# First expert's gate weight split before routing, and the second tile's x turned between gate and up

**Profiler page.** The page is one execution under the profiler, slowest core; times in us unless marked ns, Lnnn a source line. Parts: engine busy times, 40 slices in busy tenths (PEclk is TensorE's granted clock), DMA queues, the critical chain, the costliest instruction groups (busy, mean ns, idle before and its releaser), DMA issues.

```text
span 775.8 us, 9948 instructions
## 1 busy us (share of the span) xinstructions
PE 709.9 (92%) x3694; PEld 564.7 (73%) x3694; DVE 518.1 (67%) x655; ACT 401.4 (52%) x488; POOL 172.3 (22%) x107
## 2 busy tenths in 40 slices
PE   3889999999999999999999899999999999999800
PEld 3567677777888788888888577888888888888600
DVE  2635653802545445887128799999999999999537
ACT  4432225223645636323225278777777777777323
POOL 0003233333223132359640100000011000000040
PEclk9999999999999999999998799999999999999965
DMA  9992677758415522575803599999999999994163
GB/s 314 298 284 75 183 235 241 244 161 233 123 28 207 146 82 70 202 221 201 325 0 123 187 419 378 374 405 389 393 410 393 395 405 388 388 392 168 74 230 122
DMA packets 79615, 192.22 MB, mean 248 GB/s; under 512 B 14350, under 2 KB 55574, under 8 KB 73436
## 3 DMA queue, kind: packets, MB, share of 16 engines
q1 hardware_dynamic: 72196, 169.86, 62.1%
q0 software_dynamic: 4272, 11.31, 4.0%
q10 hardware_dynamic: 3112, 10.59, 3.4%
HBM read 179.10 MB, written 16.83 MB: 253 GB/s over the span
## 4 chain that ended last, share of the span: by engine, by line
PE 67%; DVE 11%; issue 10%; ACT 5%; SPq 4%; DMA 2%; POOLq 0%; POOL 0%; DVEq 0%; ACTq 0%
PE psum L819 53%; PE psum L903 2%; ACT xbuf L1443 2%; SPq L671 2%; ACT xbuf L1451 2%; PE psum L1224 2%; PE psum L936 2%; SPq L638 2%; PE psum L1077 1%; DVE moe_low L2241 1%; PE psum L889 1%; DVE xbuf L1874 1%; DVE stat L1879 1%; DMA slot<-ada_w 1%; PE psum L1100 1%
## 5 line engine op out<-in xcount | busy, mean ns | idle before, releaser
L2354 POOL TENSOR_TENSOR low_ring<-front_ring,high_ring 128x1024 fp32r<-128x1024 f32 x49 | 119.4, 2440 | 262.1 <-ACT high_ring L1348 262.1
L1348 ACT ACTIVATE high_ring<-front_ring 128x1024 fp32r<-128x1024 f32 x51 | 53.9, 1056 | 172.7 <-PE psum L819 121.0
L2241 DVE TENSOR_TENSOR moe_low<-front_ring,half_high 128x2048 fp32r<-128x2048 f32 x48 | 109.3, 2290 | 12.5 <-ACT half_high L1532 12.2
L819 PE MATMUL psum<-h_low,high_ring 128*128 128x512 f32 x288 | 107.2, 390 | 0.0
L819 PE MATMUL psum<-half_high,xsT_low 128*128 128x512 f32 x256 | 102.1, 399 | 2.7 <-DVE moe_low L2241 1.4
L819 PE MATMUL psum<-half_high,xsT_high 128*128 128x512 f32 x256 | 100.3, 392 | 0.0
L819 PE MATMUL psum<-moe_low,xsT_high 128*128 128x512 f32 x256 | 100.2, 391 | 0.0
L1532 ACT ACTIVATE half_high<-front_ring 128x2048 fp32r<-128x2048 f32 x48 | 91.7, 1916 | 12.0 <-PE psum L819 9.8
L819 PE MATMUL psum<-h_high,low_ring 128*128 128x512 f32 x224 | 91.2, 407 | 1.2 <-DVE low_ring L1742 1.2
L819 PE MATMUL psum<-h_high,high_ring 128*128 128x512 f32 x224 | 87.4, 390 | 0.0
L2241 DVE TENSOR_TENSOR moe_low<-slots,half_high 128x2048 fp32r<-128x2048 f32 x32 | 73.1, 2287 | 1.0 <-ACT half_high L1532 0.9
(11 more groups left out here) (314 smaller groups left out, 1277.4 us busy)
## 6 DMA issues: line engine op xcount, KB each, us to landing
front_ring<-w_down SPq DMA_DIRECT2D x16, 2048.0 KB, 10.6
front_ring<-w_in SPq DMA_DIRECT2D x34, 512.0 KB, 6.1
xbuf<-ada_w SPq DMA_DIRECT2D x32, 512.0 KB, 4.4
slot<-w_gate SPq DMA_DIRECT2D x8, 2048.0 KB, 10.4
front_ring<-w_up SPq DMA_DIRECT2D x8, 2048.0 KB, 10.4
slots<-w_up SPq DMA_DIRECT2D x8, 2048.0 KB, 10.8
slots<-w_gate SPq DMA_DIRECT2D x8, 2048.0 KB, 10.2
y_rows<-inout ACTq DMA_DIRECT2D x16, 512.0 KB, 10.6
```

Of the source, the lines that this page charges most:

```text
L819: mm = pe.matmul(out, lhs(a, k), rhs(b, k), start=(start and k == 0 and a == 1), stop=(stop and k == count - 1 and (a, b) == (0, 0)))
L1348: act.activation(dst, src.rearrange("p (k n) -> p k n", k=KD), ACT.Copy).then_inc(high_ready, 1)
L2241: dve.tensor_tensor(low_of(slot, h), half_of(slot, h), half_high[place].bitcast(F32), ALU.subtract).then_inc(low_dve, 1)
L2354: pool.tensor_tensor(low, src, high.bitcast(F32), ALU.subtract).then_inc(low_ready, 1)
```

**Old kernel.**

| | before |
|---|---|
| time, median of 3 | 775.98 us (774.87 to 776.4) |
| span of the profiled execution | 775.8 us |
| PE busy | 709.9 us (92%) |
| DVE busy | 518.1 us (67%) |
| ACT busy | 401.4 us (52%) |
| POOL busy | 172.3 us (22%) |
| chain that ended last | PE 67%, DVE 11%, issue 10%, ACT 5% |

**Task.**

```python
def hier_moe(h, rg_w, rg_b, re_w, re_b, w_gate, w_up, w_down):      # t: 512 tokens of 1024, 16 experts
    grp = jnp.argmax(g_logits, axis=-1)                              # top-1 group
    top_v, top_i = lax.top_k(e_in_grp, TOP_K)                        # top-2 experts in it
    for e in range(N_EXPERTS):
        he = jax.nn.silu(t @ w_gate[e]) * (t @ w_up[e])              # 1024 -> 512
        out = out + dense_w[:, e:e + 1] * (he @ w_down[e])           # 512 -> 1024

x = x + g1 * (merged @ w_out)
h2 = rms_norm(x, norm2_g) * (1 + sc2) + sh2
x = x + g2 * hier_moe(h2, ...)
```

**Modification.** ScalarE copies the first gate weight's two halves to `early_high`, which lies in slot 5 (the second down weight's place), the first ahead of its work on the residual tiles and the second after tile 1; GpSimd subtracts. ScalarE and VectorE no longer split that weight after routing, and the next halves move up. The second down weight and the gate rows load later, the first down weight earlier. TensorE turns the second tile's x between gate and up of the first. `hot_place` moves to another buffer.

```diff
+        early_high = placed_over("early_high", "front_ring", 0, [P, 8, COLS])
-        hot_place = placed_over("hot_place", "hm", 0, [P, 2 * TT, P])[:, :, :]
+        hot_place = placed_over("hot_place", "oT", 0, [P, 2 * TT, P])[:, :, :]
...
             load_in(1, 1, GATE)
-            sp.wait_ge(xs_landed[1], 16)
-            for q in range(2):
-                load_down(q, q)
-            sp.wait_ge(hm_ready, TT)
-            spread_rows(3, g2b, gate2_landed)
+            load_down(0, 0)
...
             load_in(2, 0, GATE)
+            load_down(1, 1)
+            sp.wait_ge(hm_ready, TT)
+            spread_rows(3, g2b, gate2_landed)
...
             expand(None, 0, GATE, True)
+            turn_x(1, 1)
             expand(None, 0, UP)
-            turn_x(1, 1)
...
+            def early_high_half(h):
+                act.activation(early_high[:, 4 * h:4 * h + 4, :], half_of(0, h), ACT.Copy).then_inc(half_split, 1)
+
+            act.wait_ge(moe_landed[0], 16)
+            act.wait_ge(low_ready, len(SPLITS) - len(FIRST_PIECES))
+            early_high_half(0)
             for t in range(TT):
                 x1_square(t)
                 empty_x1(t, 0)
                 empty_x1(t, 1)
+                if t == 1:
+                    early_high_half(1)
...
-            act.wait_ge(h2_dve, TT)
-            for h in range(2):
-                high_half(None, h, GATE, h, 1 if h == 0 else None)
-            act.wait_ge(xT_full, 1)
-            empty_x()
-            wait_emptied(act, "ids")
             act.wait_ge(h2_stored, 16 * TT)
             act.wait_ge(zeros_stored, 16)
             high_half(None, 2, UP, 0, 1)
-            wait_full(act, "ids_more")
+            wait_full(act, "logit3")
             high_half(None, 3, UP, 1)
+            act.wait_ge(h2_dve, TT)
+            for h in range(2):
+                high_half(None, h, 3 + GATE, h, 1 if h == 0 else None)
+            act.wait_ge(xT_full, 1)
+            empty_x()
             act.wait_ge(half_used, first_count(GATE, 1) + 1)
             silu(0)
-            high_of(1, 1, GATE, 0, 1)
-            high_of(1, 1, GATE, 1, None)
...
-            low_half(0, 0, GATE, 0)
+            low_half(2, 2, UP, 0)
             split_x(0)
-            low_half(1, 1, GATE, 1)
+            low_half(3, 3, UP, 1)
             number_tiles()
-            low_half(2, 2, UP, 0)
-            low_half(3, 3, UP, 1)
+            low_of_tile(1, 1, GATE, 0)
             weigh_choices()
-            low_of_tile(1, 1, GATE, 0)
+            low_of_tile(1, 1, GATE, 1)
             gated(0, 0, first_count(UP, 1))
             split_x(1)
-            low_of_tile(1, 1, GATE, 1)
...
             pool.memset(xs, 0.0).then_inc(xs_cleared, 1)
+            for h in range(2):
+
+                pool.wait_ge(half_split, h + 1)
+                pool.tensor_tensor(low_of(0, h), half_of(0, h), early_high[:, 4 * h:4 * h + 4, :].bitcast(F32),
+                                   ALU.subtract).then_inc(early_low, 1)
```

More of the change, by code:

```diff
@@ L506, in hybrid_layer @@
         low_dve = sem("low_dve")
+        early_low = sem("early_low")
         half_used = sem("half_used")
@@ L1227, in wait_low @@
             def wait_low(s, part, h):
-                pe.wait_ge(low_dve, (first_count(part, h) if s is None else half_count(s, part, h)) + 1)
+                if s is None and part == GATE:
+                    pe.wait_ge(early_low, h + 1)
+                else:
+                    pe.wait_ge(low_dve, (first_count(part, h) if s is None else half_count(s, part, h)) + -1)
             def expand(s, q, part, by_half=False):
@@ L1237, in expand @@
                     n = first_count(part, h) if s is None else half_place(q == 1, part, h)
-                    w = [half_high[n], low_of(3 * q + part, h)]
+                    w = [half_high[n] if s is not None or part == UP else early_high[:, 4 * h:4 * h + 4, :],
+                         low_of(3 * q + part, h)]
                     mm = split_product((bank_gate, bank_up)[part], lambda a, k: xsT[a][:, 4 * h + k, :],
@@ L1297, in _ @@
             for h in range(2):
-                pe.wait_ge(low_dve, last_pair * 12 + (11 + h))
+                pe.wait_ge(low_dve, last_pair * 12 + (9 + h))
                 n = (2 + h) % 4
```

**After the run.** The kernel now needs 1.0% more time.

The changed kernel takes 783.62 us, median of four runs (781.14 to 784.84), beside 775.90 us for the kernel before. The ratio is 1.0101, 95% interval 1.0082 to 1.012: slower by 6.4 to 9.3 us. The profiled execution has a span of 782.9 us, 7.1 us more than before. Both profiled executions were long ones of their kernel: the other three of the changed kernel had spans of 779.3 to 782.2 us, and 21 later executions of the kernel before had 771.2 to 775.3 us, median 773.8, where its profile has 775.8. So tenths of a microsecond between the two profiles say little.

The account below looks back on a forecast made before the run. VectorE was taken to bound the kernel up to the last residual sum, TensorE from the first expert on. 776.0 - 2.2 (experts) + 6.1 (GpSimd's subtractions) = 779.9 us; predicted 780.0 us, range 777.3 to 783.5.

Parts of the forecast that it names:

- GpSimd holds VectorE: Before the last residual sum: VectorE's tensor_tensor between SBUF tiles, 0.69 us otherwise, waits until 0.55 us after GpSimd's subtraction.
- the second hold: Tile 1's h2 addition at 415.46 us: GpSimd's second subtraction, following ScalarE's gap at 413.9, delays it by 2.8 us.
- The price of the holds: Ahead of the last residual sum: two GpSimd subtractions, estimated at 4.5 us each, add 6.1 us on the critical path.
- The first hold: Residual addition at 404.76 us: waits for GpSimd's first subtraction, about 403.6 to 408.1, costing 3.3 us.
- The gain at the experts: Start of the experts: closed pauses, an earlier-emptied second x and a shorter start after a stop save 2.2 us.
- both pauses on VectorE's low halves: First expert, before up and at 468.68 us: pauses of 0.85 and 0.53 us should close.
- The three parts that the prediction names: Start of the experts: two pauses close, 0.85 and 0.53 us; ScalarE empties the second tile's x about 0.9 us sooner.
- the shorter start after a stop: TensorE at the start of the experts: counted within the 2.2 us saved, without a size of its own.
- a longer pause of TensorE: TensorE: a longer pause can add a little time through its clock; no size given.
- The other side: Whole kernel: GpSimd waits or its subtractions slip between VectorE's operations, leaving only the gain, 773.8 us; faster by over 0.2%: 0.13.
- ScalarE's copies and the earlier down weight: Copies fit ScalarE's gaps; the first down weight loads ahead of the gathers in an idle stretch, costing nothing.

**Why the prediction was right in its direction and short in its size.**

The main cause of the slowdown is that each of GpSimd's two new subtractions holds a VectorE operation that reads both operands from SBUF, on the chain of the residual sums, to 0.55 or 0.56 us past the end of GpSimd's instruction. Two additions of 0.69 us took 4.23 and 4.59 us, and the residual sums 24.5 us instead of 17.0. With the two subtractions given to VectorE after the router, and the rest of the change kept, they took 17.0 us again and the kernel 776.2 us, against 783.6 with the change and 775.7 before.

**GpSimd holds VectorE: right in kind.** It was read off two operations of the kernel before, of 2.77 and 2.89 us, that ended 0.55 us after GpSimd's. The runs agree, and say which operations were held: with the additions written as scalar_tensor_tensor nothing was gained (783.1 us, again 4.23 us); with one of their operands in PSUM they ran in 0.69 us beside a whole subtraction and the kernel took 779.7 us; with GpSimd's work in four pieces each no addition was held longer than 0.26 us and no operation longer than 0.95 us, and it took 778.6 us. The prediction had laid the hold on tensor_tensor between SBUF tiles. The form made no difference (4.23 us in both), and that is where the price of the second hold went wrong.

**The price of the holds: 6.1 us said, 7.4 us measured.**
- The first hold was put at 3.3 us and was 3.54. GpSimd's subtraction took 4.78 us, not the estimated 4.5.
- The second was put at 2.8 us, on the addition of h2 at 415.46 us (tile 1), and cost 3.90. The step that failed: the prediction named only tensor_tensor as held, and passed over the operation just ahead of that addition, which reads two tiles from SBUF as well. In the kernel before it is

```profile
414.14 1.29 DVE L2066 SCALAR_TENSOR_TENSOR rot_pT<-xbuf,small,mqk 128x1024 f32<-128x1024 f32 x1
```

With the residual additions reading one operand from PSUM there is no first hold, and ScalarE's second copy stays in its old gap (411.48 to 413.39 us). There the second subtraction, from 413.47 us, held this very operation, for 3.85 us. In the changed kernel the first hold had moved both engines, so the second subtraction (417.03) met another operation, tile 2's last residual addition (417.53), with 4.03 us still to run. The shift changed which operation was held, and hardly the price. Each hold cost about what was left of the GpSimd instruction when VectorE arrived (3.54 us of 3.68 left, 3.90 of 4.03), and both times that was most of it.

**The gain at the experts: 2.2 us said, 2.09 us measured in its place, and nothing to be seen of it in the whole time.** From the first to the third turn of x it is there, and both pauses on VectorE's low halves closed. (The three parts that the prediction names, 0.85, 0.53 and 0.9 us, come to 2.28. For the shorter start after a stop it gives no size: in the kernel before, the first matmul behind these two pauses took 0.50 and 0.51 us, most others of its shape 0.39 or 0.40. That a longer pause of TensorE adds time through its clock, no run shows: TensorE stood 0.62 us ahead of gate in the changed kernel as in the kernel before, and the granted clock over gate was 1.00 in both.) But between the last residual addition and the end only 1.1 us of it is left (355.1 us against 356.2): 0.66 us more passed ahead of the first turn (23.50 us against 22.84) and 0.33 us behind the third (304.38 against 304.05).
- Ahead of the first turn, TensorE's four transposes took 1.09 us instead of 0.63 and the logits' matmuls 6.65 instead of 6.46, with the granted clock at 0.50 in 426 to 432 us. The change isn't shown to be the reason. With no hold at all (VectorE doing the subtractions) they took 1.09 and 6.65 us too, and 1.05 and 6.66 in a kernel that is the same as the one before up to this point, with the turn alone moved. The profiled execution of the kernel before was the odd one: all six others took 1.05 to 1.09 and 6.65 or 6.66 us.
- In the whole time: take from each median what its residual sums lasted beyond 17.0 us. That leaves 776.2 us for the changed kernel, 775.3 with the other form of the addition, 775.8 with an operand in PSUM and 775.0 with GpSimd in pieces, beside 775.9, 775.7, 775.5 and 775.5 for the kernel before. This is an estimate: the sums are read from one profile each, and by the intervals of the times each difference can be off by some 1.5 us. All four lie between 0.4 us gained and 0.3 lost, not at 2.2 gained. Where the rest of the 2.09 us goes is open.

**The forecast, 780.0 us with 777.3 to 783.5, missed by 0.1 us at its upper end.** It put 3.9 us on the kernel before, and the medians are 7.7 us apart: 1.3 us more for the holds, and 2.5 us because, by the estimate above, the gain of 2.2 doesn't appear in the whole time. In the two profiles, 7.1 us apart, the 3.2 us beyond the forecast are 1.3 us of the holds, 1.1 us of the smaller gain, and 0.8 us from the stretch ahead of the change. There the work is the same in all these kernels, and the first residual multiplication came anywhere from 401.04 to 403.36 us in the profiled executions; the range had no room for that.

**The other side, 773.8 us if GpSimd's work cost nothing,** did not come about even without the holds: the kernel with these subtractions on VectorE took 776.2 us. There VectorE was at them until 443.60 us and x waited for it: TensorE stood 1.68 us ahead of gate instead of 0.62, and ran gate in 7.33 us instead of 5.73 at a granted clock of 0.77. The two come to 2.7 us, more than the 2.1 us saved at the start of the experts.

**ScalarE's copies and the earlier down weight cost nothing, as was said,** as far as the residual sums go: the run with the subtractions on VectorE had both, and these sums took 17.0 us as before. What the moved loads do further on no run separates.

**What to carry to other kernels.**

Here the idle GpSimd was no free place for two subtractions while VectorE was on the critical path: they cost the residual sums 7.4 us. Look at what VectorE does in such a window. In the changed kernel and in those with the other form and with an operand in PSUM, the first operation to start there that reads two SBUF tiles, a tensor_tensor or a scalar_tensor_tensor, was held with 3.67 to 4.44 us of the GpSimd instruction left, and lost 3.54 to 4.24 us. An estimate that charges it with what is left comes to within 0.2 us of that. Two ways out were tried. With one operand of the additions in PSUM the first hold was gone, and the residual sums lasted 20.9 us instead of 24.5; with GpSimd's instruction in four pieces they lasted 20.6 us, which halved the loss. When a delay is added early, shift all engines by it to see what the second one meets; here that changed the operation, and its price by less than 0.1 us. And a gain that is read off one stretch of one profile has to be looked for in the whole time too.

**What the runs showed of the hardware.**

- Short GpSimd instructions beside the busy VectorE cost both sides in this kernel. Four subtractions of 128x512 took 6.61 and 7.54 us in place of 4.6 us for the same work in one; VectorE lost 3.6 us in all instead of 7.4.
- A VectorE operation that reads PSUM and writes PSUM took 0.70 us for 128x512, where the one that writes SBUF takes 0.69. Beside GpSimd's subtraction (403.85, 405.30 and 406.76 us) it took 0.70 us as well.
- Reading two SBUF tiles was not the only case of a hold. In the kernel before, a tensor_scalar of 128x16 that reads one SBUF tile took 2.26 us from 369.79 us, and ended 0.04 us after a GpSimd subtraction (372.05 against 372.01); it took 2.26 or 2.27 us in the other kernels too. A tensor_scalar of 128x16 that reads PSUM, at 444.03 us of the changed kernel, took 0.17 us.
- The held additions of the changed kernel have no idle time in brackets, and 0.02 us of issue ahead of them in the chain: the wait is inside their durations of 4.23 and 4.59 us. It shows in the group of the eight additions, with a mean of 1.62 us and a median of 0.69.
- The same 24 matmuls of gate took 5.73 to 5.87 us in three kernels, the changed one and the one before among them, and 7.32 to 7.37 us in four others. The granted clock over them was 1.00 in the three and 0.77 in the four. In each of the four TensorE had stood idle for 1.4 to 1.7 us at one time between the last short matmul without use and gate, and in the three for no more than 0.62 us at a time. That this pause is the cause is not shown.
